# Keys and values of all heads made in the keys' stage and kept in HBM, own tokens spread among the raw tiles

## The diff under test

Each tile of the keys' stage now multiplies out keys (two heads at a time, features on partitions) and values (128 tokens, all heads), copies both out in bf16, and stores them to two tensors in HBM. The squares of the keys are summed by one-column matmuls on TensorE instead of a reduction on VectorE. The four own tiles stand at places 2, 5, 8 and 11 and are projected raw like the others; their normalised form is made aside in chunks and kept as before. In attention nothing is multiplied out: each head's keys (in both half orders) and values are loaded from HBM in eight chunks. The weights, the rotary tables of the queries, the identity and the absorbed key weights are loaded earlier or in another order. The keys of the first head can be loaded during the neighbours' part, whose buffers moved elsewhere.

```diff
@@ tiles and buffers
-OWN = 12
 NT = 16
+HALO = 16
+OWNT = (2, 5, 8, 11)
+XORD = (*range(14), HALO, 14, 15)
...
+    kT_d = nc.dram_tensor("kT_keep", [H, 128, S], BF16).ap()
+    v_d = nc.dram_tensor("v_keep", [64, 128, 1024], BF16).ap()
...
@@ sync engine: loads and stores
+        def store_k(n):
+            t, j = divmod(n, 4)
+            e.wait_ge(a_kc, n + 1)
+            e.dma_start(out=kT_d[2 * j:2 * j + 2, :, t * 512:(t + 1) * 512].rearrange("h p s -> p h s"), in_=k3(kst[n % 3], 2)).then_inc(d_kst[n % 3], 16)
+
+        def store_v(n):
+            v_done(e, n)
+            e.dma_start(out=v_d[n], in_=vst_k[n % 3]).then_inc(d_vst[n % 3], 16)
...
+        for t in range(1, NT + 1):
+            for j in range(4):
+                store_k(4 * t - 4 + j)
+                store_v(4 * t - 4 + j)
+                if j == 1 and t + 2 < NT:
+                    table_tile(t + 2)
+                if t >= 15:
+                    if t == 15 and j == 0:
+                        e.wait_ge(a_prj, 15)
+                    for x in range(3):
+                        out, src = TQ_PARTS[12 * (t - 15) + 3 * j + x]
+                        e.dma_start(out=out, in_=src).then_inc(d_tq, 16)
...
-        e.wait_ge(s_phase, 4 * PH_KEYS)
-        for r0, src in ((0, cosP), (32, cosP), (64, sinP), (96, sinP)):
-            e.dma_start(out=tabq[r0:r0 + 32, 0:2048], in_=src[96:128, 0:2048]).then_inc(d_tq, 16)
-            for i in range(2):
-                e.dma_start(out=tabq[r0:r0 + 32, 2048 + i:2049 + i], in_=src[32 * i:32 * i + 32, 2048:2049]).then_inc(d_tq, 16)
...
+        for u in range(8 * H):
+            h, i = divmod(u, 8)
+            cs = slice(i * 1024, (i + 1) * 1024)
+            if h > 0:
+                e.wait_ge(p_pv, 128 * h - 64 + 8 * i + 8)
+                e.wait_ge(p_v2a, 128 * h - 64 + 8 * i + 8)
+            if u >= 3:
+                e.wait_ge(d_kst[u % 3], KST_AT[u % 3] + 48 * (u // 3))
+                e.wait_ge(d_vst[u % 3], KST_AT[u % 3] + 16 * (u // 3))
+            e.dma_start(out=KT[:, cs], in_=kT_d[h, :, cs]).then_inc(d_kst[u % 3], 16)
+            e.dma_start(out=KX[0:64, cs], in_=kT_d[h, 64:128, cs]).then_inc(d_kst[u % 3], 16)
+            e.dma_start(out=KX[64:128, cs], in_=kT_d[h, 0:64, cs]).then_inc(d_kst[u % 3], 16)
+            e.dma_start(out=VV[:, cs].rearrange("p (n d) -> p n d", n=8), in_=v_d[8 * i:8 * i + 8, :, h * 128:(h + 1) * 128].rearrange("n p d -> p n d")).then_inc(d_vst[u % 3], 16)
...
-        for i in range(16 * H):
-            cs = slice(i % 16 * 512, (i % 16 + 1) * 512)
-            e.wait_ge(k_ev, i + 1)
-            if i >= 2:
-                e.wait_ge(d_kx[i % 2], 32 * (i // 2))
-            e.dma_start(out=KX[0:64, cs], in_=KT[64:128, cs]).then_inc(d_kx[i % 2], 16)
-            e.dma_start(out=KX[64:128, cs], in_=KT[0:64, cs]).then_inc(d_kx[i % 2], 16)
...
@@ TensorE, keys' stage
+        def make_k(n):
+            t, j = divmod(n, 4)
+            if n == 0:
+                e.wait_ge(d_wkv, 32)
             if j == 0:
                 e.wait_ge(a_kvn, t + 1)
-            if n >= 2:
-                e.wait_ge(a_skn, n - 1)
-            b = 4 + 2 * (n % 2)
+            b = turn("k", n)
+            for hh in range(2):
+                h = 2 * j + hh
+                inst = chain(e, PB[b + hh], [(wkv[:, c, h * 128:(h + 1) * 128], kvnT[:, c, t * 512:(t + 1) * 512]) for c in range(2)])
+            inst.then_inc(a_tk, 1)
...
+        def make_v(n):
             kk = slice(n * 128, (n + 1) * 128)
+            b = turn("v", n)
             for half in range(2):
-                inst = chain(e, PB[b + half], [(kvnT[:, c, kk], wkv[:, c, half * 512:(half + 1) * 512]) for c in range(2)])
-            inst.then_inc(a_tk, 1)
+                inst = chain(e, PB[b + half], [(kvnT[:, c, kk], wkv[:, c, 1024 + half * 512:1536 + half * 512]) for c in range(2)])
+            inst.then_inc(a_v, 1)
...
+        def sums_kr(t):
+            if t < NT:
+                e.wait_ge(a_sqr, t + 1)
+                e.wait_ge(a_t, t + 1)
+            elif t == NT:
+                e.wait_ge(a_ls, NT)
+            else:
+                e.wait_ge(a_krc, NT + 1)
+            inst = None
+            if t < NT:
+                for j in range(4):
+                    inst = e.matmul(PB[3][:, j:j + 1], lhsT=sqr[:, j * 128:(j + 1) * 128], rhs=onesh[:, 0:1], start=True, stop=True)
+            for i, j in nsets(t):
+                n = 4 * i + j
+                e.wait_ge(a_skn, n + 1)
+                for hh in range(2):
+                    for jj in range(4):
+                        o = ncol(t, i) + 4 * jj + 2 * (j % 2) + hh
+                        inst = e.matmul(PB[3][:, o:o + 1], lhsT=sqK[n % 4][:, hh * 512 + jj * 128:hh * 512 + (jj + 1) * 128], rhs=ones[:, 0:1], start=True, stop=True)
+            inst.then_inc(a_krs, 1)
...
+        for t in range(1, NT):
+            n = 4 * t - 4
+            make_k(n)
+            make_v(n)
+            proj_c(t, 0)
+            make_k(n + 1)
+            make_v(n + 1)
+            proj_c(t, 1)
+            if t in OWNT:
+                proj_q(t, 0)
+            sums_kr(t)
+            make_k(n + 2)
+            make_v(n + 2)
             sum_c(t)
-            if t >= 1:
-                knorm(t - 1, 2)
-            sum_r(t)
-            ones_x(t + 1)
-            if t >= OWN:
-                proj_q(t - OWN)
-            if t >= 1:
-                knorm(t - 1, 3)
-            if t >= OWN:
-                sum_q(t - OWN)
+            if t in OWNT:
+                proj_q(t, 1)
+            if t < NT - 1:
+                ones_x(x_next(t)[0])
+            if t in OWNT:
+                sum_q(t)
+            make_k(n + 3)
+            make_v(n + 3)
+            if t == 13:
+                proj_q(HALO, 0)
+                ones_x(14)
+            if t < NT - 1:
+                proj_r(t + 1)
+            if t == 13:
+                sum_q(HALO)
         for j in range(4):
-            knorm(NT - 1, j)
-        proj_q(4)
-        sum_q(4)
+            make_k(4 * NT - 4 + j)
+            make_v(4 * NT - 4 + j)
+            if j == 1:
+                sums_kr(NT)
+        sums_kr(NT + 1)
...
@@ TensorE, attention
-        def make_1(h, g):
-            gs = slice(g * 512, (g + 1) * 512)
-            bk, bv = ring("g", 16 * h + g)
-            slot_free("g", 16 * h + g)
...
-        for g in range(4):
-            make_1(0, g)
-            make_2(0, g)
         e.wait_ge(d_qx, QX_AT)
...
-            if n in GEN_AT:
-                make_1(*GEN_AT[n])
...
-            if n in GEN_AT:
-                make_2(*GEN_AT[n])
...
@@ ScalarE, keys' stage and attention
+        def k_squares(n):
+            t, j = divmod(n, 4)
             e.wait_ge(a_tk, n + 1)
-            if n >= 2:
-                e.wait_ge(a_red, n - 1)
-            b = 4 + 2 * (n % 2)
-            act(sqK[n % 2], psum[:, b * 512:(b + 2) * 512], AF.Square).then_inc(a_skn, 1)
+            if n == 0:
+                e.wait_ge(t_cos, 2)
+            if n >= 4:
+                e.wait_ge(a_krs, t + 1 if j < 2 else t + 2)
+            b = kbank("k", n)
+            act(sqK[n % 4], psum[:, b * 512:(b + 2) * 512], AF.Square).then_inc(a_skn, 1)
+
+        def v_copy(n):
+            e.wait_ge(a_v, n + 1)
+            if n >= 3:
+                e.wait_ge(d_vst[n % 3], 16 * (n // 3))
+            b = kbank("v", n)
+            act(vst_k[n % 3], psum[:, b * 512:(b + 2) * 512], AF.Identity).then_inc(a_vca, 1)
...
-        def k_out(h, g):
-            i = 16 * h + g
-            e.wait_ge(k_mm, i + 1)
-            act(KT[:, g * 512:(g + 1) * 512], PB[ring("g", i)[0]], AF.Identity).then_inc(k_ev, 1)
...
@@ VectorE, keys' stage and attention
-        def k_sums(t, j):
-            n = 4 * t + j
+        def k_copy(n):
             e.wait_ge(a_skn, n + 1)
-            e.tensor_reduce(out=rstdk[:, n * 8:(n + 1) * 8], in_=sqK[n % 2].rearrange("p (a b) -> p a b", a=8), axis=AX.X, op=ALU.add).then_inc(a_red, 1)
-
-        def r_sums(t):
+            if n >= 3:
+                e.wait_ge(d_kst[n % 3], 16 * (n // 3))
+            b = kbank("k", n)
+            e.tensor_copy(out=kst[n % 3], in_=psum[:, b * 512:(b + 2) * 512]).then_inc(a_kc, 1)
+
+        def v_copy(n):
+            e.wait_ge(a_v, n + 1)
+            if n >= 3:
+                e.wait_ge(d_vst[n % 3], 16 * (n // 3))
+            b = kbank("v", n)
+            e.tensor_copy(out=vst_k[n % 3], in_=psum[:, b * 512:(b + 2) * 512]).then_inc(a_vc, 1)
+
+        def kr_sums(t):
             e.wait_ge(a_krs, t + 1)
-            e.tensor_copy(out=krs[:, 4 * t:4 * t + 4], in_=PB[3][:, 0:4]).then_inc(a_krc, 1)
-
-        def q_keep(i):
-            n, d0 = QTILES[i][1], QTILES[i][0]
-            e.wait_ge(b_sqq, i + 1)
             inst = None
-            for c in range(3):
-                inst = ts(cq[:, c, d0:d0 + n], PB[1 + c][:, 0:n], col("qng", c), None, ALU.mult)
+            if t < NT:
```

(240 more changed lines are left out.)

530 lines of the change are left out of this document (205 added, 325 removed).

## The computation

```python
z = rms_norm(x, norm1_g) @ w_in                      # x: (2, 8192, 1024)
u, v, c_q, c_kv, k_rope, gate_logits = split(z)      # c_q 384, c_kv 256, k_rope 64
q = rms_norm((rms_norm(c_q, q_norm_g) @ w_uq).reshape(B, S, 8, 192), q_head_g)
kv = (rms_norm(c_kv, kv_norm_g) @ w_ukv).reshape(B, S, 8, 256)
k_nope, v = kv[..., :128], kv[..., 128:]
k = rms_norm(concat([k_nope, k_pe]), k_head_g)       # then rope on the last 64 of q and k
p = softmax(q @ k.T / sqrt(192)); o = p @ v          # 8192 keys, bidirectional
y_b = o @ w_b_o
# then the gMLP mixer, gates, output projection, and the conv gated MLP
```

## Where the time went without the edit

| what | before |
|---|---|
| time, median of 3 runs | 2718.32 us (2718.27 to 2721.83) |
| the profiled execution's own time | 2721.32 us |
| its span on the slowest core | 2719.8 us (cores: 2707.2 to 2719.8) |
| busy: TensorE, VectorE, ScalarE, GpSimd | 92%, 74%, 61%, 18% |
| granted TensorE clock, mean | 0.977 |
| HBM read, written | 159.58 MB, 13.11 MB |

### One profiled run, no edit

The page is one execution under the profiler, slowest core; times in us unless marked ns, Lnnn a source line. Parts: engine busy times, 40 slices in busy tenths (PEclk is TensorE's granted clock), DMA queues, the critical chain, the costliest instruction groups (busy, mean ns, idle before and its releaser), DMA issues.

```text
span 2719.8 us, 58748 instructions; the slowest of 8 cores (2707.2 to 2719.8 us)
## 1 busy us (share of the span) xinstructions
PE 2498.4 (92%) x19562; PEld 1264.5 (46%) x19562; DVE 2024.4 (74%) x1823; ACT 1671.6 (61%) x1817; POOL 478.7 (18%) x431
## 2 busy tenths in 40 slices
PE   4877776999999999999999999999999999999999
PEld 1332334545455454554545545444455554444444
DVE  4766684999999998999999999985511158744981
ACT  4663483988889888898888988873211124421440
POOL 3642171000000000000000000002433223431440
PEclk9998897999999999999999999999999999999999
DMA  8744102000000000000000000430164244764655
GB/s 162 132 122 132 43 1 51 24 13 16 11 17 14 14 16 10 17 14 13 15 11 17 14 13 15 81 77 10 12 115 40 24 98 57 93 105 88 89 68 115
DMA packets 141067, 134.76 MB, mean 50 GB/s; under 512 B 41968, under 2 KB 123248, under 8 KB 140016
## 3 DMA queue, kind: packets, MB, share of 16 engines
q0 software_dynamic: 91392, 66.89, 18.2%
q1 hardware_dynamic: 49392, 64.11, 8.1%
HBM read 159.58 MB, written 13.11 MB: 63 GB/s over the span
## 4 chain that ended last, share of the span: by engine, by line
PE 49%; DVE 34%; issue 10%; ACT 3%; DMA 1%; POOL 1%; DVEq 1%; SPq 0%; ACTq 0%; POOLq 0%
PE psum L326 29%; DVE big L1289 26%; PE psum L1007 5%; DVE big L1280 4%; ACT big L1017 3%; PE psum L719 2%; PE psum L721 2%; PE psum L723 2%; PE psum L739 2%; PE psum L748 2%; DVE big L1497 1%; DVE big L1385 1%; POOL big L1711 1%; PE psum L784 1%; PE psum L763 1%
## 5 line engine op out<-in xcount | busy, mean ns | idle before, releaser
L1017 ACT ACTIVATE big<-psum,big 128x1024 bf16<-128x1024 f32 (+3 forms) x1143 | 1215.0, 1108 | 337.8 <-PE psum L326 243.4
L1289 DVE TENSOR_TENSOR big<-big 128x2048 f32<-128x2048 bf16 (+3 forms) x558 | 1192.9, 2141 | 52.8 <-ACT big L1017 7.1
L326 PE MATMUL psum<-big 128*128 128x512 bf16 (+4 forms) x5510 | 1027.7, 344 | 124.6 <-DVE big L1280 42.8
L326 PEld LDWEIGHTS psum<-big 128*128 128x128 bf16 x5510 | 483.9, 98 | 653.4 <-issue 198.2
L1017 ACT ACTIVATE big<-psum 128x1024 bf16<-128x1024 f32 (+7 forms) x454 | 318.0, 721 | 497.0 <-PE psum L326 394.6
L719 PE MATMUL psum<-big 64*128 64x512 bf16 x1024 | 387.1, 378 | 32.3 <-DVE big L1497 20.6
L720 PE MATMUL psum<-big 64*128 64x512 bf16 x1024 | 389.6, 380 | 0.0
L722 PE MATMUL psum<-big 64*128 64x512 bf16 x1024 | 387.7, 379 | 0.0
L724 PE MATMUL psum<-big 64*128 64x512 bf16 x1024 | 387.2, 378 | 0.0
L721 PE MATMUL psum<-big 64*128 64x512 bf16 x1024 | 387.2, 378 | 0.0
L723 PE MATMUL psum<-big 64*128 64x512 bf16 x1024 | 386.9, 378 | 0.0
(11 more groups left out here) (97 smaller groups left out, 2206.4 us busy)
## 6 DMA issues: line engine op xcount, KB each, us to landing
big<-wup POOLq DMA_DIRECT2D x44, 512.0 KB, 6.0
big<-big SPq DMA_DIRECT2D x320, 64.0 KB, 2.0
big<-xkv POOLq DMA_DIRECT2D x12, 1024.0 KB, 11.9
big<-wdn POOLq DMA_DIRECT2D x16, 704.0 KB, 8.6
big<-xq SPq DMA_DIRECT2D x5, 1640.0 KB, 20.0
big<-xkv SPq DMA_DIRECT2D x4, 2048.0 KB, 10.3
out<-big SPq DMA_DIRECT2D x32, 256.0 KB, 6.7
xn_keep<-big SPq DMA_DIRECT2D x4, 1024.0 KB, 10.7
```

What stands on the lines that cost most here:

```text
L326: inst = e.matmul(out, lhsT=l, rhs=rh, start=(i == 0), stop=(i == len(pairs) - 1))
L1017: return e.activation(out=out, in_=in_, func=func, **kw)
L1289: return e.tensor_tensor(out=out, in0=in0, in1=in1, op=op)
```

## Timing with the edit

New time over old: 1.009, so slower.

| | before | after |
|---|---|---|
| time of the comparison | 2718.3 us (2717.7 to 2721.8) | 2743.1 and 2743.6 us |
| ratio, 95% interval | | 1.009 (1.0065 to 1.0114) |
| span of the profiled execution | 2719.8 us | 2742.1 us |

The kernel became 25 us slower.

What follows compares the result with a forecast made beforehand. VectorE was taken to pace attention and TensorE the keys' stage: 2718 - 106 (attention) + 31 (keys' stage) - 18 (small gains) = 2625 us. Predicted 2622 us, range 2585 to 2668 us; faster 0.95, same 0.01, slower 0.04.

Steps and rivals of the forecast that it cites:

- the keys' stage would cost 31 us: Keys' stage: with TensorE binding at about 17 us a tile, queries begin at about 350 us, not 318.8 us.
- The sum: Keys' stage: start near 45 us, 15 tiles at 17.1, own tiles 24, last set 7; about 335 us before waits.
- the rival that was named: Keys' stage: stores and copies bind, not TensorE; 25 us a tile, 130 us more, about 2745 us; slower 0.04.
- attention would fall by 106 us: Attention, first to last scores: 1023 steps at 1.21 us, not 1.318 us, are 1242 us, 106 us less.
- 1.21 us a step: Attention: rate after the last making of keys and values in the old kernel, 76 steps in 92.3 us, applied to 1023 steps.
- the new attention already: Old kernel's last 76 attention steps, behind the last making of keys and values, taken as the changed kernel's rate.
- the short stretches: Queries to first scores: waits of 5 us for tables, 8 us for weights, 9 us of first groups go; 18 us kept.

## Looking back

### Why the forecast was wrong

The kernel took 2743 us, 25 us more than before, and the forecast was 2622 us. **The main cause of the measured outcome is the keys' stage: it ends 105.5 us later (424.3 us and not 318.8 us), and that is more than the 83 us that attention (55.8), the way from the queries to the scores (20.4) and the rest (7.0) give back.** Where the 7 us behind attention come from is open.

**Wrong: the keys' stage would cost 31 us, by adding TensorE's matmuls for each tile.** The sum was about 335 us from work alone (its terms, 45, 256.5, 24 and 7 us, make 332.5) and 15 us for all waits. The work was about right: a one-column matmul took 0.03 us and not 0.06 us, and once the wait below was gone three tiles with one own among them (a tile of the core's own tokens, with 27 matmuls more) took 59 to 61 us, where the sum had 57. The waits were the mis-sized term, 89 us and not 15. The 74 us between:

- 26 us: GpSimd normalises half of each own tile in two chunks of some 6 us each, and holds one of the two buffers for the tokens' scale factors, for which ScalarE waits before the next tile but one, 7.1 to 7.5 us each time. Both stand in the changed program. With a third buffer the stage ended 26.4 us earlier and the kernel took 2717.4 to 2718.6 us, the time of the kernel before. That one wait is as large as the whole measured slowdown. TensorE's clock is part of it: behind each such wait the granted clock was 0.5 (1.2 of 2.4 GHz) for 6.8 us, and with the third buffer it was 1.0 from 93 to 253 us. *GPSIMD Engine Reference* of the Trainium skill, section 3.1, has GpSimd at 1.96 times VectorE's time for a two-input fp32 addition of 2048 elements. The trace agrees for a multiplication of 128x1024 from fp32 to bf16, with 2.35 us on GpSimd and 1.22 us on VectorE, 1.92 times.
- 17 us: two orders. The tables, worked out between tile 0 and tile 1, made that interval 40.8 us (15.2 before), and the last copy of the rotary keys to the upper partitions, issued behind stores, left TensorE idle for 12.2 us. With both put back tile 1 came 6.9 us earlier (its interval was 26.8 us, and tile 0 came 7.0 us later), the idle time was 3.3 us, and the stage ended 17.0 us earlier. The kernel gained only 8 to 12 us, in part since TensorE then waited 4.0 us for the queries' tables.
- The rest, 31 us if the two add up (they were not run together): behind the sums of the last tile the stage took 22 us besides the wait for the copy, and the sum had 7 us; 2 to 4 us in three tiles are some 13 us over the stage. With the values left out altogether, TensorE lost 16 matmuls a tile, but the intervals stayed at 18.6 to 21.8 us and the stage ended 29 us earlier, not the 57 us that 256 matmuls at 0.223 us make. So TensorE's work alone doesn't set them, and what does is open. That run also had a lower granted clock (0.87 and not 0.95 from 100 to 300 us), so it understates a little what the matmuls cost.

**Wrong: the rival that was named.** The strongest way to end slower was to be stores and copies that bind the stage. With the stores cut to an eighth the stage ended 1.3 us earlier, so it isn't the stores; the copies were not tested by themselves. The slower end came, by waits between engines, and that 2745 us was the price put on this rival and 2743 us the time measured is luck.

**Half right: attention would fall by 106 us; it fell by 55.8 us.** That VectorE sets the pace, with its running sums of the exponentials (pair sums, one for two steps), was right. With the pair sum halved attention took 1167 us and not 1292 us; with the loads of seven heads left out it took 1289.8 us on a core that took 1290.4 us with them. The step that failed is the rate: 1.21 us a step, from the last 76 steps of the kernel before, called "the new attention already". The true rate was 1.263 us: 32 pair sums with the gap behind each, at 2.40 us, and 4.8 us at the boundary make 81.6 us for a block of 64. The stretch was measured short: the first scores of its first step start at 1715.7 us, 0.9 us ahead of the matmul from which the 92.3 us were counted, so 76 steps took 93.2 us, or 1.227 us each. That is 13 of the 50 us. And it was the tail: the new kernel too ran its last 76 steps in 94.2 us, where 76 steps at the same place of its other blocks took 94.3 to 96.4 us, mostly 96. That the tail is faster because the scores there run ahead of the sums with no next block to wait for is argued, not tested.

**The price of a copy shows the same, and the trace of the kernel before had it.** 124 copies of values at 0.685 us, 85 us of VectorE, went away, and 55.8 us came back. In the kernel before, two pair sums with a copy between them start 2.81 us apart, and 2.40 us without, so that most copies cost 0.41 us each: a copy starts without the 0.1 us that VectorE loses between two pair sums, and the next pair sum starts as the copy ends. With the dearer ones at the starts of blocks all 124 add up to 53 us, which leaves 3 us of the 55.8 us.

*Perfetto Trace Analysis* of the Trainium skill, section "Identifying the Most-Contended Engine", warns that the busy share of matmuls is a poor measure of how close TensorE is to its limit. The trace agrees: from 640 to 720 us TensorE's matmuls are busy 75.3 of 80 us and its weight loads 34.5 us, while VectorE's pair sums make 72% of the chain of waits there, and with the pair sum halved the same matmuls of attention ran in 1167 us and not 1292 us.

**Right: the short stretches.** Earlier tables, weights and no first groups of keys were to give 18 us between the queries and the first scores, and gave 20.4 us: 15.4 us up to the first matmul of the neighbours' part, where waits for tables and weights of 13 us were to go, and 6.5 us in the first groups, where 9 us were to go, less 1.5 us that the neighbours' part took longer.

### What to carry to other kernels

When work is moved into an earlier stage, its price there is not the busy time of the engine that gets it, but what the slots, buffers and in-order queues of that stage allow: write down for each buffer that the diff has touched who frees it last, above all where the slow engine reads it. A rate for "the stage without that work" must not be read from the tail of a stage; build it from one period of the engine that binds, gap and boundaries included, and try it on the middle. And the price of an instruction on a binding engine is what it adds to that engine's period, not how long it is busy: compare the period with it and without it in the trace at hand. Here a copy was busy for 0.685 us and added 0.41 us, and of 85 us of copies 56 us came back.

### What the runs showed of the hardware

- Less work lowered the granted clock. With the values left out of the keys' stage, TensorE was busy 155 and not 174 of 200 us, and its mean granted clock was 0.87 and not 0.95; with a third buffer for the scale factors it was busy 183 us at 0.99. A wide matmul took 0.410, 0.391 and 0.381 us from start to end in these three. Here work taken out of a stage whose period hardly fell came back in part as slower matmuls.
- 25.7 MB fewer written beside the loads (DMA share 0.60 and not 0.86) changed no interval from tile to tile by more than 1.5 us (25.1 and 23.6 us; a run with the stores as they were had 24.8 us there), and about 6 MB of loads for each of seven heads beside attention cost nothing that could be measured (1290.4 and 1289.8 us).
- Between two pair sums of VectorE, each of which needs the one before it, there was never less than 0.10 us, and in 94% of the 465 cases just that, 4% of the 2.29 us that one takes. A copy that doesn't need the pair sum starts without that gap: it is busy for 0.685 us and puts the next pair sum off by 0.41 us.
